# Transposing DMAs in place of TensorE transposes in layer 1's attention

**Profile.** How to read it: one execution, slowest core, us unless ns; L and a number is a source line. 1 busy time by engine, 2 the same in 40 slices (tenths; PEclk the granted TensorE clock), 3 DMA queues, 4 the chain that set the end, 5 groups by cost and what they waited for, 6 DMA issues and landing times.

```text
span 3062.0 us, 60276 instructions; the slowest of 8 cores (3051.8 to 3062.0 us)
## 1 busy us (share of the span) xinstructions
PE 2911.9 (95%) x21924; PEld 1829.4 (60%) x21980; DVE 1771.0 (58%) x4519; ACT 936.3 (31%) x2057; POOL 149.5 (5%) x285
## 2 busy tenths in 40 slices
PE   3399999999999999999999999999999999999997
PEld 1255556556666666666665654666666666666664
DVE  0578854755555555555545698657455555555547
ACT  3257850441111111111113588406111111111125
POOL 0000000000000000000000000000000000000000
PEclk7599999999999999999999999999999999999998
DMA  9967789468666575767675811655864434344422
GB/s 236 172 117 119 125 177 190 76 121 146 115 119 105 103 124 100 118 104 131 103 125 124 165 31 24 128 145 103 141 120 83 81 72 82 64 77 83 76 51 111
DMA packets 53310, 343.48 MB, mean 112 GB/s; under 512 B 5624, under 2 KB 10008, under 8 KB 17184
## 3 DMA queue, kind: packets, MB, share of 16 engines
q0 software_dynamic: 40208, 286.64, 54.3%
q1 hardware_dynamic: 12816, 52.99, 5.4%
HBM read 607.30 MB, written 21.01 MB: 205 GB/s over the span
## 4 chain that ended last, share of the span: by engine, by line
PE 86%; DMA 6%; DVE 3%; ACT 2%; issue 2%; another core or an unknown queue 0%; DVEq 0%; POOL 0%; ACTq 0%; SPq 0%; POOLq 0%
PE P L1823 21%; PE P L1811 21%; PE P L1773 17%; PE P L1518 6%; PE P L1007 4%; DMA ring<-w_all 4%; PE P L873 4%; PE P L1794 3%; PE P L731 3%; PE P L325 2%; PE P L839 1%; DMA gmv<-ggf 1%; DMA xT<-x_keep 1%; PE P L955 1%; ACT Pr L1102 1%
## 5 line engine op out<-in xcount | busy, mean ns | idle before, releaser
L1486 DVE SCALAR_TENSOR_TENSOR xT<-P,modT,xT 128x386 f32<-128x386 f32 (+3 forms) x1152 | 676.2, 594 | 521.4 <-PE P L1773 374.6
L1477 ACT ACTIVATE c<-P,table_s 128x386 f32<-128x386 f32 (+2 forms) x264 | 172.4, 654 | 1209.4 <-PE P L1811 1208.5
L1773 PE MATMUL P<-gT,ring 128*128 128x386 bf16 (+1 forms) x2784 | 487.7, 317 | 0.0
L1823 PE MATMUL P<-hT,ring 128*128 128x386 bf16 (+1 forms) x2928 | 480.0, 319 | 2.1 <-DVE c L1924 2.1
L1811 PE MATMUL P<-hT,ring 128*128 128x388 bf16 (+1 forms) x2928 | 480.8, 318 | 0.0
L1823 PEld LDWEIGHTS P<-hT,ring 128*128 128x128 bf16 x2928 | 286.3, 98 | 169.7 <-issue 4.2
L1811 PEld LDWEIGHTS P<-hT,ring 128*128 128x128 bf16 x2928 | 283.8, 98 | 164.7
L1773 PEld LDWEIGHTS P<-gT,ring 128*128 128x128 bf16 x2784 | 270.6, 97 | 160.4
L1933 DVE TENSOR_TENSOR gT<-c,P 128x386 bf16<-128x386 f32 (+1 forms) x264 | 140.9, 534 | 372.3 <-PE P L1823 342.9
L296 POOL DMA_DIRECT2D ring<-w_all x211 | 112.0, 532 | 2098.3 <-PE P L1823 1106.9
L1811 PE MATMUL P<-hT,far 128*128 128x388 bf16 (+1 forms) x1296 | 213.1, 318 | 0.0
(11 more groups left out here) (203 smaller groups left out, 3111.1 us busy)
## 6 DMA issues: line engine op xcount, KB each, us to landing
ring<-w_all POOLq DMA_DIRECT2D x211, 1024.0 KB, 13.4
far<-w_all POOLq DMA_DIRECT2D x52, 1024.0 KB, 11.9
xT<-x SPq DMA_DIRECT2D x4, 2320.0 KB, 44.1
away<-w_all POOLq DMA_DIRECT2D x9, 1024.0 KB, 16.6
xT<-x SPq DMA_DIRECT2D x2, 4060.0 KB, 21.7
y<-yb SPq DMA_DIRECT2D x8, 772.0 KB, 3.4
x_keep<-xT SPq DMA_DIRECT2D x4, 1288.0 KB, 7.1
xT<-x_keep SPq DMA_DIRECT2D x1, 3605.0 KB, 31.1
```

The lines of the kernel that those rows point to most:

```text
L1477: act.activation(out=r[:, 0:p], in_=bank[at_bank["gate", fc, ti]][:, 0:p], func=AF.Identity, bias=tab("cb", l * 44 + fc, l * 44 + fc + 1), ...
L1486: ins = dve.scalar_tensor_tensor(out=xT[:, m, xc(a):xc(a) + p], in0=bank[b][:, 0:p], scalar=modT[:, l, gate + m, 0:1], in1=xT[:, m, xc(a): ...
L1773: ins = pe.matmul(bank[b][:, 0:z - a], v[:, k, (m % 8) * 128:(m % 8 + 1) * 128], gT[g % 2][:, k, fw(a):fw(z)], start=(k == 0), stop=(k == 3))
L1823: ins = pe.matmul(bank[b][:, 0:z - a], v[:, 16 + k, :], hT[:, k, hc(a):hc(z)], start=(k == 0), stop=(k == NCH - 1))
```

**Old kernel.**

- time, median of 3: 3066.08 us (3064.37 to 3066.11)
- profiled execution: 3063.17 us, span of its slowest core 3062.0 us
- spans of the 8 cores: 3051.8 to 3062.0 us
- mean granted TensorE clock: 0.980 to 0.983
- busy share of the span: TensorE 95%, VectorE 58%, ScalarE 31%, GpSimd 5%
- DMA: 343.48 MB moved, mean 112 GB/s
- chain that ended last: TensorE 86%, DMA 6%, VectorE 3%, ScalarE 2%

**Task.**

```python
def sink_attention(q, k, v, mask, sinks):
    s = jnp.einsum('bnqkgd,bnjkd->bnkgqj', q, k) * (HEAD_DIM ** -0.5)
    s = jnp.where(mask[None, :, None, None], s, NEG)
    m = jnp.maximum(s.max(axis=-1), sk)          # sk: a learned sink per head
    p = jnp.exp(s - m[..., None])
    p = p / (p.sum(axis=-1) + jnp.exp(sk - m))[..., None]
    o = jnp.einsum('bnkgqj,bnjkd->bnqkgd', p, v)
```

**Change tried.** In layer 1 the probabilities `P` and the roped queries `qb` of whole blocks are no longer transposed by TensorE into PSUM and copied out by VectorE and ScalarE. SyncE issues for each block one transposing DMA for the queries (128 x 512, bf16) and two for the probabilities (128 x 1024 each), from on-chip memory to on-chip memory. The small blocks and layer 0 stay with TensorE. The transposed probabilities lie in another order of chunks, in both layers. In layer 1 the transposed keys no longer share a PSUM bank with the transposed queries, and come behind the projection of the gating MLP. SyncE's issues are ordered by step.

```diff
--- before.py
+++ after.py
@@ -70,6 +70,10 @@
 
 
 KEYS_AT = 14
+
+
+TURN_P = (False, True)
+TURN_Q = (False, True)
 
 
 def slab_list():
@@ -798,7 +802,11 @@
 
         def ktr_beside(t):
 
-            return kv_at(t - 1) is not None and inside(t - 2) and qs[pn(t - 2)[1]] != "small"
+            return not TURN_Q[l] and kv_at(t - 1) is not None and inside(t - 2) and qs[pn(t - 2)[1]] != "small"
+
+        def by_dma(turn, n):
+
+            return turn[l] and qs[n] != "small"
 
         def before(p, n):
 
@@ -899,7 +907,7 @@
             busy[q] = ("q_Ts" if qs[n] == "small" else "q_T", (l, p, n))
 
         def pe_scores(p, n):
-            pe.wait_ge(*at("q_Ts" if qs[n] == "small" else "q_T", (l, p, n)))
+            pe.wait_ge(*at("q_Ts" if qs[n] == "small" else "q_turned" if TURN_Q[l] else "q_T", (l, p, n)))
             if qs[n] == "small":
                 q = nxt()
                 at_bank["s", p, n, 0] = q
@@ -951,7 +959,7 @@
                 for par in range(2):
                     for kc in range(2):
                         for jj in range(2):
-                            k = par * 4 + kc * 2 + jj
+                            k = par * 4 + jj * 2 + kc
                             ins = pe.transpose(out=bankb[q][:, k * 128:(k + 1) * 128],
                                                in_=P[i][:, par * 2 + jj, kc * 128:(kc + 1) * 128], identity=ident)
                 ins.then_inc(*up("p_tr", (l, p, n, i)))
@@ -978,15 +986,14 @@
                                         by_time(PTs[:, r(i, par)])[:, :, 4 + k:5 + k], start=False,
                                         stop=(i == 1 and k == 3))
             else:
-                pe.wait_ge(*at("p_Td", (l, p, n, 0)))
-                pe.wait_ge(*at("p_T", (l, p, n, 1)))
+                pe.wait_ge(*at("p_turned0" if TURN_P[l] else "p_Td", (l, p, n, 0)))
+                pe.wait_ge(*at("p_turned1" if TURN_P[l] else "p_T", (l, p, n, 1)))
                 for i in range(2):
                     for par in range(2):
                         for kc in range(2):
                             ins = pe.matmul(bank[q][64 * par:64 * par + 64, i * 256:(i + 1) * 256],
                                             V[p][:, qs[n] - 1 - kb0 + kc, i * 64:(i + 1) * 64],
-                                            PT[i][:, par * 4 + kc * 2:par * 4 + kc * 2 + 2, :], start=(kc == 0),
-                                            stop=(kc == 1))
+                                            PT[i][:, par * 4 + kc:par * 4 + kc + 3:2, :], start=(kc == 0), stop=(kc == 1))
             ins.then_inc(*up("pv_mm", (l, p, n)))
             busy[q] = ("o_T", (l, p, n))
 
@@ -1048,7 +1055,7 @@
                     pe_ada(0, ada_at(t))
                 if early <= t and inside(t):
                     pe_q(*pn(t))
-                if inside(t - 2):
+                if inside(t - 2) and not by_dma(TURN_Q, pn(t - 2)[1]):
                     pe_qtr(*pn(t - 2))
                 if ktr_beside(t):
                     pe_ktr(1, kv_at(t - 1), at_bank["qtr", *pn(t - 2)], True)
@@ -1066,7 +1073,7 @@
                     pe_ktr(1, kv_at(t - 1))
                 for unit in u_at(t):
                     pe_gate_unit(l, *unit)
-                if inside(t - 3):
+                if inside(t - 3) and not by_dma(TURN_P, pn(t - 3)[1]):
                     pe_ptr(*pn(t - 3))
                 if inside(t - 2):
                     pe_scores(*pn(t - 2))
@@ -1094,7 +1101,7 @@
                 s = st[i]
                 act.wait_ge(*at("nm", (l, p, n, i)))
                 if before(p, n):
-                    act.wait_ge(*at("p_tr", (l, *before(p, n), i)))
+                    act.wait_ge(*at("p_turned%d" % i if TURN_P[l] else "p_tr", (l, *before(p, n), i)))
                 elif l:
                     kept(act, M["first"])
                 for hh in range(4):
@@ -1284,7 +1291,8 @@
             q = at_bank["q", p, n]
             dve.wait_ge(*at("q_mm", (l, p, n)))
             if p * nq + n >= 2:
-                dve.wait_ge(*at("q_tr", (l, *pn(p * nq + n - 2))))
+                old = pn(p * nq + n - 2)
+                dve.wait_ge(*at("q_turned" if by_dma(TURN_Q, old[1]) else "q_tr", (l, *old)))
             dve_rope((l, "q", p, n), bank[q][0:R, :], qb[(p * nq + n) % 2][0:R, :], 8, R, rope_index("q", b)).then_inc(
                 *up("q_rope", (l, p, n)))
             last_rope.append(("q_rope", (l, p, n)))
@@ -1444,14 +1452,22 @@
                 sp.dma_start(out=M["gain"][:, :], in_=gain_d[l:l + 1, :].to_broadcast([128, 1024])).then_inc(
                     *up("gain_in", l, 16))
 
-            sp.wait_ge(*at("h_small", l))
-            if l:
-                all_kept(sp)
-                sp_gain()
-            for p in range(2):
-                if p and l == 0:
-                    sp.wait_ge(*at("q_mm", (0, 0, 6)))
-                    sp_gain()
+            def sp_turn_q(p, n):
+                sp.wait_ge(*at("q_rope", (l, p, n)))
+                if before(p, n):
+                    sp.wait_ge(*at("s_mm", (l, *before(p, n), 1)))
+                sp.dma_start(out=qT[:, :, :], in_=qb[(p * nq + n) % 2][:, :], transpose=True).then_inc(
+                    *up("q_turned", (l, p, n), 16))
+
+            def sp_turn_p(p, n):
+                for i in range(2):
+                    sp.wait_ge(*at("p_norm", (l, p, n, i)))
+                    if before(p, n):
+                        sp.wait_ge(*at("pv_mm", (l, *before(p, n))))
+                    sp.dma_start(out=PT[i][:, :, :], in_=P[i][:, :, :].rearrange("p h n -> p (h n)"),
+                                 transpose=True).then_inc(*up("p_turned%d" % i, (l, p, n, i), 16))
+
+            def sp_new_keys(p):
                 n10, nsm = len(kvs) - 2, len(kvs) - 1
                 cols = slice(128 * p, 128 * p + 128)
                 sp.wait_ge(*at("k_f32", (l, p, n10)))
@@ -1462,6 +1478,21 @@
                 sp.dma_start(out=kws_o[l, :, 127, cols], in_=ks_[4:8, :]).then_inc(*up("kv_out", (l, p, 2), 16))
                 sp.wait_ge(*at("v_f32", (l, p, nsm)))
                 sp.dma_start(out=vws_o[l, :, 127, cols], in_=vs_[4:8, :]).then_inc(*up("kv_out", (l, p), 16))
+
+            sp.wait_ge(*at("h_small", l))
+            if l:
+                all_kept(sp)
+                sp_gain()
+            sp_new_keys(0)
+            for t in range(steps):
+                if l == 0 and t == 9:
+                    sp_gain()
+                if t == len(kvs) + 2:
+                    sp_new_keys(1)
+                if inside(t - 2) and by_dma(TURN_Q, pn(t - 2)[1]):
+                    sp_turn_q(*pn(t - 2))
+                if inside(t - 3) and by_dma(TURN_P, pn(t - 3)[1]):
+                    sp_turn_p(*pn(t - 3))
 
         pe_side(), act_side(), dve_side(), pool_side(), sp_side()
         return actA, qs, M
```

**Predicted.** Three nearly level engines bound layer 1's attention, VectorE pacing once TensorE is lighter; 9 steps at about 1.0 us and 7 at 0.7 us give 9.0 + 4.9 = 13.9 us, so 3066.1 - 13.9 = 3052 us, range 3044 to 3078.

**Effect.** The kernel now needs 0.92% more time.

The changed kernel takes 3095.43 us (median; lowest 3090.43), against 3066.1 us before on the same chip: the ratio is 1.0092, 95% interval 1.0068 to 1.0116. It is slower by about 28 us. The medians here count every run, also those in which the chip's cores ran at a lower clock (one of these four, 3615.78 us; without it the median is 3091.92 us), while the ratios leave such runs out, so small differences are read from the ratios. The profiled execution's slowest core is core 5 with 3090.9 us; the cores now lie between 3070.4 and 3090.9 us, where before they lay between 3051.8 and 3062.0 us.

A forecast was written before the change was run, and what follows sets the result against it.

The forecast's parts named there:

- a gain of 13.9 us: Over the 16 block steps of layer 1's attention: 9.0 + 4.9 = 13.9 us less, from 3066.1 us to 3052.
- pricing the DMAs by means: Layer 1's added DMAs, called the weak term: no transposing DMA to read a price from, so judged by a store's landing.
- the 48 transposing DMAs: Added in layer 1's attention: two of 256 KB and one of 128 KB per step, with no time charged.
- a store from SyncE's queue that lands in 3.4 us: A 772 KB store, taken as an estimate to leave room for 640 KB a step in layer 1's attention.
- busy share of 0.32 and 0.22: The 16 DMA engines' share in two 40 us stretches of layer 1's attention, called only that busy.
- roughly 8 us of slack between normalising and use: In layer 1, probabilities are used after the next step's query and key projections, so some 8 us pass.
- The rival: Small pieces or sharing with weight loads: a step's three transposes over 14 us, 16 steps grow 2.5 us, 3106 us; slower 0.22.
- TensorE's 23.3 us: Removed from TensorE in layer 1's attention: 256 probability transposes, 17.1 us, and 64 of queries, 6.2 us.
- 9 steps: Steps of layer 1's attention taken at TensorE's rate, shrunk by about 1.0 us each, 9.0 us in all.
- 7 steps: Steps of layer 1's attention taken at VectorE's rate, 11.0 / 16 = 0.7 us each, 4.9 us in all.
- VectorE would pace: In layer 1's attention VectorE is relieved least, by 11.0 us of copies, and sets the pace once TensorE is lighter.

**Why the prediction was wrong.**

**What decided the time.** The prediction was 3052 us, range 3044 to 3078, with a gain of 13.9 us; measured were 3095.43 us, ratio 1.0092 (1.0068 to 1.0116). The main cause is that the transposing DMAs share the 16 DMA engines with the weight slabs that GpSimd issues during layer 1's attention (the stage from here on), and land only about when these slabs do. With those seven slabs cut to a sixteenth the changed kernel took 3057.32 us and the kernel before 3063.72 us; with the slabs whole, but issued in quarters one at a time, the changed kernel took 3066.14 us against 3069.85, ratio 0.9985 (0.9975 to 0.9995). A transpose of probabilities lands in 3.1 us as a rule, in 13 us behind two slabs, and in 21 us where on the slowest core two of them and one slab started within 2 us of each other. On that core TensorE waited four times for transposing DMAs, 29.8 us in all, 15.1 of them in the last-named place; before it had no wait for a DMA in the stage.

**The step that failed: pricing the DMAs by means.** The prediction added nothing to the time for the 48 transposing DMAs. It took a store from SyncE's queue that lands in 3.4 us and the DMA engines' busy share of 0.32 and 0.22 as signs of room. As a median it held: 3.1 us. But a share of 0.32 over 40 us was not a third of the engines' time at every moment; it was two slabs that filled them for some 13 us (0.32 x 40) and next to nothing otherwise. Slabs are issued at four places in the stage and transposes stand in every step, so they could hardly miss each other. The transposes are not light either: between 1760 and 1800 us, where no slab is loaded, they alone raise the engines' busy share from 0.01 to 0.32. A landing of 13 us is more than the roughly 8 us of slack between normalising and use, which the prediction had rightly sized (behind a landing of 12.6 us TensorE waited 4.6 us, so 8.0) and then compared with the wrong landing.

**The rival was named, with the wrong shape.** The prediction's way to end slower was small pieces or sharing with weight loads, over 14 us in every one of 16 steps, and 3106 us. Sharing was right; it struck at four places, not in 16 steps, and ended at 3095 us. Small pieces were not the reason: plain copies of whole 2 KB rows in the place of the transposes took 3082.91 us and also landed in up to 13.4 us, plain copies in 256-byte pieces 3086.06 us. The Trainium skill, page "DMA: Bandwidth & Descriptors", section "Queues, rings and completion order", says that each engine goes round between its queues by whole packets. The traces agree as far as slabs and small transfers are under way together and end together. As an estimate, if the packets that the profile counts took strict turns, a plain copy of 128 rows would pass a pair of slabs of 288 packets in about half of their 15.8 us; it needed 13.4. How the engines share in detail stays open.

**What the transposing adds.** The transposes seem to cost more than plain copies of the same bytes: ratio 1.0092 (1.0068 to 1.0116) against 1.0053 (1.0037 to 1.0069) in whole rows and 1.0057 (1.0035 to 1.0078) in pieces of 256 bytes. These were measured on another occasion and the intervals just overlap, so the times alone don't prove it. In the traces the excess is in one meeting, where a slab and the transposes start together. With transposes the slab took 8.9 to 21.2 us on the eight cores, over 11 us on two of them; with the probabilities alone turned by DMA it took 10.1 to 29.8 us, over 11 us on six. With plain copies in as many pieces it took 9.0 to 10.9. The slowest core is the time, so one long stall is enough. The Trainium skill, page "Advanced Engine Details and Errata", section "X-Bar Transpose (TRN2)", calls transposing DMAs as fast as ordinary ones; alone the trace shows 3.1 us for 256 KB against 2.3 us for a plain copy in rows and 2.9 us in pieces, but in this meeting a transpose landed in up to 21.6 us (29.9 us with the probabilities alone), a copy in pieces in at most 11.7. Why some cores fall into it was not found.

**The stall also cost clock.** The granted clock is 1.00 in this stage before. Around the longest wait of the slowest core the profile has:

```profile
1878.00:1894.00 16.00, 0.90 (x8) 0.36 (x7) 0.83 (x5) 1.30 (x6) 0.00 (x0) 0.65 1.16 87
1894.00:1904.00 10.00, 10.00 (x45) 4.05 (x42) 7.37 (x30) 7.40 (x23) 0.00 (x0) 0.71 0.34 67
1904.00:1914.00 10.00, 8.39 (x50) 3.65 (x49) 9.20 (x40) 8.41 (x27) 0.00 (x0) 1.00 0.35 69
```

(us, TensorE busy, its weight loads, VectorE, ScalarE, GpSimd, granted clock, DMA share, GB/s). TensorE idles for 15 us, the clock falls, and the 10 us after that are full of work at a mean of 0.71 of 2.4 GHz, so for much of them at the lower level of 1.2 GHz. The gating MLP's projection shows the price: 320 matmuls of 379 ns before, 397 to 398 after, over the whole stage. As an estimate that is 320 x 18.5 ns = 5.9 us on this core. The prediction had no term for it.

**The gain was real, but about half of the forecast.** TensorE's 23.3 us did leave, and where no slab is near the steps are shorter. TensorE between two loads in the changed kernel:

```profile
1781.86 0.61 PE L938 MATMUL P<-KT,qT 64*128 64x256 bf16 x8
1782.79 3.61 PE L881 MATMUL P<-ring,hT 128*128 128x512 bf16 x16 [0.33 <-DVE qb L1253]
...
1792.44 0.61 PE L938 MATMUL P<-KT,qT 64*128 64x256 bf16 x8
```

A step takes 10.6 to 11.0 us, from 11.4 to 11.5 before, and 9.5 where it had been 10.1. The prediction gave 9 steps a shrinkage of 1.0 us at TensorE's rate, a size for which it had no working (23.3 / 16 is 1.46), and 7 steps 0.7 us at VectorE's. With the slabs cut to a sixteenth TensorE waits 12 times for VectorE's roping, 10.8 us in all, where it had been 2.1 us in 6 waits; VectorE itself waits only 8.8 us between 1760 and 1930 us. So VectorE paces both kinds of step, and each is worth some 0.6 us. With the slabs cut in both kernels the changed one is 3063.72 - 3057.32 = 6.4 us ahead (some 8 us by the ratios 0.9996 and 0.9970). That VectorE would pace was in the prediction; it was applied to 7 steps of 16.

**How the terms add up.** On core 5, the slowest after, the span grew by 30.8 us. The stage's first query projection already began at 1724.41 us, where it had been 1719.20; the other runs put that start at 1716 to 1727 us on the same core, in kernels with and without the change, so this 5.2 us is taken for scatter. As a rough estimate the waits of 29.8 us, the clock's 5.9 and this 5.2, less 16 x 0.6 = 9.6 for shorter steps, make 31.3.

**What to carry to other kernels.**

A DMA with a tight deadline is priced by what can be under way in the DMA engines with it, in time, not by its median landing or the engines' mean share: look for the largest transfer that can be issued just before or beside it and compare that one's landing with the slack. If the large transfers aren't urgent, issue them in parts, each when the one before has landed; here that turned a loss of 0.92% into a gain of 0.15%. Taking work from an engine is worth only as much as the next engine allows, in every step where that one is nearly as full.

**What the runs showed of the hardware.**

A transposing DMA from on-chip memory to on-chip memory of 128 x 1024 bf16 lands in 3.1 us, one of 128 x 512 in 2.4; plain copies of these sizes in 2.3 and 2.0. SyncE's issue takes 1.2 us for a transpose and 0.47 us for a plain copy in rows. Beside slabs a transpose's issue took up to 10.9 us in the changed kernel and 22.4 us with the probabilities alone turned by DMA, so later DMAs of that queue started late too; a plain copy's issue kept its length. Between slab loads the three transposes of a step kept the DMA engines busy for about a third of the time. Transposes and a 1 MB load that start within some 3 us of each other slowed each other to 15 us and more on five of sixteen cores in two traces, 29.9 us at worst, which plain copies of the same size and number of pieces did not do (at most 11.7 us).
